# Raw tokens for the step sizes, and a split second output product, in one layer kernel on eight cores

## The chip, the cores and the metric

The kernel runs on the eight cores of one Trainium2 chip, four on each of two dies. Every core runs the same program on its own tokens; nothing is exchanged between cores. The metric is the device time in microseconds of the slowest core. Before the change it is 464.55 us, the median of three runs.

## What is computed

The reference is one layer of a hybrid encoder, for a prompt of 1024 tokens and a sample of 256. The normalised input is projected once; three groups of heads use the projection (windowed attention, a bidirectional state-space scan, attention into a memory); their outputs are joined and projected back; a gated feed-forward network with a short convolution follows.

```
h = rms_norm(x, norm1_w)
q, k, v, z, xbc, dt_raw, mq = jnp.split(h @ w_in, ...)
attn_out = windowed_gqa(q, k, v, attn_sink)          # |i-j| <= 128, 16 heads of 64
ssm_out  = ssd_bidirectional(z, xbc, dt_raw, ...)    # dt = softplus(dt_raw + dt_bias), 2 x 8 values per token
mem_out  = memory_attention(mq, mk, mv)
x = x + jnp.concatenate([attn_out, ssm_out, mem_out], axis=-1) @ w_out
u = dwconv_centred(rms_norm(x, norm2_w) @ w_ffn_up, ffn_conv_w, ffn_conv_b)
gate, up = u[..., :D_FF], u[..., D_FF:]
return x + (jax.nn.silu(gate) * up) @ w_ffn_down
```

## The kernel before

Each core owns 172 tokens; with one neighbour on each side this is a window of 174 columns (`W`). For the scan it works on all tokens of its sequence, laid out as a circle of 1036 columns (`AW`) that is cut in three pieces of 346, 344 and 346 (`CUTS`). Features lie on the 128 partitions, tokens along the free dimension, and the 1024 features are eight blocks `k`.

**Weights** come in chunks of 128 output columns, 118 in all, through a ring of slots that SyncE fills in order. The numbers of chunks run in the order of the program: B and C of the scan, X, V, K, memory, the queries (Q), O1 and O2 (the two halves of the output product, eight chunks each; O2 is the one that takes the windowed attention's output), UP (44 chunks of the feed-forward network, gate and up in turn) and DN (22 chunks).

**Three forms of a product** stand on TensorE. In the *three passes* (`passes`, lines 397 to 399) weights and tokens are each split into a high and a low half of a shorter format, and high x high, high x low, low x high are added. The *whole* product (`whole_pass`, line 414) uses fp32 as it is; the trace shows each such product as two passes. The *halved* product (`halved_passes`, lines 429 and 430) streams the high and the low half of the operand side by side (348 columns) against the high half of the weights, and its high half (174 columns) against their low half. Chunks of this form are in the list `HALVED`: every second chunk from FOLD = UP + 6 on, and all of DN. For each, ScalarE makes the high half (`make_high`, line 1104) and VectorE the low half (`make_low`, line 1632).

**The step sizes** (lines 531 to 538): for each of the three cuts, eight blocks of two split products against 32 and 16 columns of weights (`wdt2`). VectorE scales the result with the tokens' inverse norm (`step_rows`, line 1215, tile `dt_raw`), TensorE turns it into a token-major layout with twelve small products (`dt_tok`, line 545), and VectorE computes the softplus (`step_sizes`, line 1219). In between stand three products of chunk B+1. The sums of squares of the tokens are made earlier by `square_groups` (line 481): products with 32 output rows each, four side by side in four column groups of the array, which `sums` and a product with ones (line 527) then join.

**The ticks**: the loop from V to LAST issues on each engine one tick per step. For the 16 pairs of heads and token tiles a tick `i` holds scores (line 681), a chunk of O1 in eight of the ticks, values of tick i-5 (line 700) and the transposes of tick i-3 (line 689). VectorE masks the scores, makes weights, copies the output of tick i-5 out of PSUM (`output`, line 1507) and the transposed weights (`weights_copy`, line 1502); ScalarE takes the exponentials, scales, and copies its part of the transposed weights (line 1023).

**Behind the ticks** come the eight O2 chunks as whole products. After each, VectorE adds it to the residual (`residual`, line 1515), ScalarE scales the sum for the next product and squares it (`summed`, lines 1075 and 1076), and TensorE adds up the squares with a product with ones (`square_sum`, line 786). Behind the first UP chunk the last two squares follow; ScalarE makes the inverse root `r2`, GpSimd multiplies it with the mask of valid tokens, and VectorE needs it to normalise the UP chunks and to fold it into the operand of FOLD.

Each engine runs its own instructions in the order in which they are written; they wait for one another by counting semaphores. TensorE's results go to eight PSUM banks in turn, and a bank is opened again when its reader has freed it.

Of the kernel before, what the change touches and what calls it, by code (L numbers as in the profile page):

```python
# [85 lines left out]
HIGHS, HALVES_AHEAD = 6, 3  # L86
FOLD = UP + 6
HALVED = list(range(FOLD, DN, 2)) + list(range(DN, NCHUNK))
# [79 lines left out]
def build(nc, ap, out, rows_dram):  # L168
    with ExitStack() as ctx:
# [21 lines left out]
        halves.close()  # L191
        h_raw, h_n = sb("h_raw", [P, 2 * HW + MEM]), sb("h_n", [P, 2, HW])
# [14 lines left out]
        sums, xs = sb("sums", [P, AW], held=one), sb("xs", [P, KC, AW], held=one)  # L207
# [6 lines left out]
        tri, dt_raw = sb("tri", [TW, 4, TW], held=two), sb("dt_raw", [4 * NS, AW], held=two)  # L214
# [5 lines left out]
        wdt, wdt2 = sb("wdt", [P, KC, 2 * NS], held=two), sb("wdt2", [P, KC, 2, 2 * NS], F32R, held=two)  # L220
# [19 lines left out]
        h_sin = sb("h_sin", [P, HW], held=three)  # L240
        rows = sb("rows", [P, 2 * NS, W], held=three)
# [26 lines left out]
        y_out = sb("y_out", [P, 2, OWN], held=five)  # L268
# [119 lines left out]
        with nc.Block() as block:  # L388

            @block.tensor  # L390
            def _(pe):
# [39 lines left out]

                def circle(cols):
                    return (lambda k: a_hi[:, k, cols]), (lambda k: a_lo[:, k, cols])
# [41 lines left out]
                def square_groups(first):  # L475
# [3 lines left out]
                    for j, (a, b) in enumerate(CUTS):  # L479
                        for g in range(4):  # L480
                            m = T.matmul(totals[j][g * GROUP:(g + 1) * GROUP, 0:b - a], mats[:, ONES, 0:GROUP], xs[:, first + g, a:b],  # L481
                                         start=(first == 0), stop=(first == 4))
# [61 lines left out]
                for i in range(2 + NO):  # L544
                    m = T.matmul(ps[0:tile_rows(i), 2 * NS * i:2 * NS * (i + 1)], dt_raw[:, tile_columns(i)], cv[0:4 * NS, PAIR:PAIR + 2 * NS], start=True, stop=True)
# [250 lines left out]
                for c in range(UP, DN):  # L796
                    if c < FOLD:
                        whole_product(c, own_x, (lambda k: pe.wait_ge(S["x1_scaled"], k + 1)) if c == UP else None)
                    elif c in HALVED:
                        pe.wait_ge(S["low_half"], HALVED.index(c) + 1)  # L800
                        ps = banks.open(pe, ("proj", c, 0))
                        for k in range(KC):
                            if c == FOLD:
                                pe.wait_ge(S["folded_low"], k + 1)
                            m = halved_passes(ps, c, k, folded2(k), W, k == 0, k == KC - 1)
                        m.then_inc(S["filled"], 1)
                        chunk_done[c] = ("filled", len(banks.uses))
                    else:
                        whole_product(c, folded, by="act")
                    if c == UP:  # L810
                        square_sum(KC - 2)
# [1204 lines left out]
```

## Time and profile before

| | |
|---|---|
| runs before | 464.55 us median (464.43 to 465.0) |
| profiled execution | 464.76 us; span of its slowest core, core 5, 463.0 us; cores 460.2 to 463.0 us |
| busy share of the span | TensorE 98%, VectorE 68%, ScalarE 52%, GpSimd 16% |
| granted clock of TensorE, mean of the core | 0.996 on cores 1, 4, 5 and 6; 0.999 to 1.000 on the others |
| DMA | 72.26 MB, 156 GB/s |

The trace shows, for each engine, every instruction with its start and its length, and what ended the idle time before it.
### The profile page before, as it was taken

To read this page: it belongs to the slowest core of one execution; us is meant where nothing else is said; L and a number is where in the kernel's file an instruction comes from. 1 tells how busy PE (TensorE), PEld (TensorE's weight loads), DVE (VectorE), ACT (ScalarE), POOL (GpSimd) and SP (SyncE) were. 2 spreads that over 40 slices of the span, in tenths; PEclk is the share of its full clock that TensorE was granted. 3 is DMA by queue.
4 is the path that set the end of the run, shared out by engine and by line. 5 is a ranking of instruction groups with operands and counts; after the bars stand their busy time and mean duration, and the time that the engine had idled before them with its cause. 6 is when DMAs were issued, how large, how long until landed. Compare 5 with 4: busy or idle time off the path is not lost.

```text
span 463.0 us, 8677 instructions; the slowest of 8 cores (460.2 to 463.0 us)
## 1 busy us (share of the span) xinstructions
PE 451.6 (98%) x3161; PEld 421.5 (91%) x3161; DVE 316.8 (68%) x724; ACT 241.2 (52%) x526; POOL 74.4 (16%) x120
## 2 busy tenths in 40 slices
PE   3999999999999999999999999999999999999997
PEld 3977999999999889998988768999999999999997
DVE  1866689489864787765688686115777777789571
ACT  3855135532540665764376676225656566686530
POOL 0217054222352500061201000000000000000110
PEclk9999999999999999999999999999999999999999
DMA  7955011110955535673424212556777786878720
GB/s 209 317 170 151 2 45 47 45 47 2 287 148 210 186 110 164 193 201 125 136 93 138 90 50 65 158 196 200 217 235 223 241 236 236 228 231 241 271 76 23
DMA packets 20169, 72.26 MB, mean 156 GB/s; under 512 B 2572, under 2 KB 2972, under 8 KB 20000
## 3 DMA queue, kind: packets, MB, share of 16 engines
q1 hardware_dynamic: 18576, 66.61, 45.8%
q0 software_dynamic: 1552, 5.10, 4.3%
q8 instruction: 25, 0.41, 0.3%
q14 instruction: 16, 0.13, 0.1%
HBM read 70.99 MB, written 0.72 MB: 155 GB/s over the span
## 4 chain that ended last, share of the span: by engine, by line
PE 94%; DMA 3%; DVE 1%; ACT 1%; SPq 1%; issue 0%
PE banks L414 35%; PE banks L429 13%; PE banks L397 6%; PE banks L398 6%; PE banks L399 6%; PE banks L430 6%; DMA xs<-in_x 3%; PE banks L681 3%; PE banks L572 2%; PE banks L700 2%; PE banks L689 2%; PE banks L537 2%; PE banks L555 1%; PE banks L446 1%; PE banks L457 1%; PE banks L481 1%
## 5 line engine op out<-in xcount | busy, mean ns | idle before, releaser
L414 PE MATMUL banks<-acts_f,w_all 128*128 128x174 f32 (+1 forms) x1040 | 172.4, 320 | 0.0
L414 PEld LDWEIGHTS banks<-acts_f,w_all 128*128 128x128 f32 x1040 | 159.9, 190 | 5.6 <-issue 2.2
L429 PE MATMUL banks<-acts,high_of 128*128 128x344 f32 (+1 forms) x328 | 92.0, 357 | 0.0
L397 PE MATMUL banks<-acts,w_hi 128*128 128x346 f32 (+3 forms) x192 | 64.2, 334 | 0.8 <-DVE acts L1163 0.8
L398 PE MATMUL banks<-acts,w_hi 128*128 128x346 f32 (+3 forms) x192 | 62.7, 327 | 0.0
L399 PE MATMUL banks<-acts,w_lo 128*128 128x346 f32 (+3 forms) x192 | 62.7, 326 | 0.0
L429 PEld LDWEIGHTS banks<-acts,high_of 128*128 128x128 f32 x328 | 61.7, 188 | 0.0
L430 PE MATMUL banks<-acts,w_lo 128*128 128x174 f32 (+1 forms) x240 | 58.3, 243 | 0.0
L1104 ACT ACTIVATE high_of<-w_all 128x1024 fp32r<-128x1024 f32 x41 | 42.6, 1049 | 11.5 <-PE banks L430 11.5
L430 PEld LDWEIGHTS banks<-acts,w_lo 128*128 128x128 f32 x240 | 45.8, 191 | 0.0
L1632 DVE TENSOR_TENSOR w_lo<-w_all,high_of 128x1024 fp32r<-128x1024 f32 x30 | 36.7, 1224 | 9.9 <-ACT high_of L1104 9.9
L397 PEld LDWEIGHTS banks<-acts,w_hi 128*128 128x128 f32 x192 | 36.8, 191 | 2.7 <-DVE acts L1163 1.2
L1201 DVE SCALAR_TENSOR_TENSOR c_out<-c_in,cv,c_out 128x1034 f32<-128x1034 f32 x24 | 35.4, 1476 | 4.5 <-ACT c_out L892 3.9
L398 PEld LDWEIGHTS banks<-acts,w_hi 128*128 128x128 f32 x192 | 36.8, 192 | 0.4
L399 PEld LDWEIGHTS banks<-acts,w_lo 128*128 128x128 f32 x192 | 36.7, 191 | 0.3
L1110 ACT ACTIVATE u_raw<-banks 128x174 f32<-128x174 f32 x38 | 12.1, 317 | 31.0 <-PE banks L430 26.4
L1837 POOL DMA_DIRECT2D out<-y_out x7 | 3.8, 547 | 139.8 <-DVE y_out L1668 139.8
L430 PE MATMUL banks<-acts,w_hi 128*128 128x172 f32 x88 | 21.4, 243 | 0.0
L962 ACT ACTIVATE h_sq<-h_raw 128x174 f32<-128x174 f32 (+2 forms) x18 | 7.0, 388 | 23.2 <-PE banks L460 13.5
L1484 DVE CUSTOM_DVE_ANT_0 acts_f<-banks,acts_f 87x348 f32<-87x348 f32 x32 | 17.2, 573 | 2.4 <-PE banks L681 2.4
L1701 POOL TENSOR_TENSOR w_lo<-w_all,w_hi 128x1024 fp32r<-128x1024 f32 x7 | 17.9, 2565 | 4.0 <-ACT w_hi L842 3.9
L1012 ACT ACTIVATE acts_f<-acts_f 87x349 f32<-87x349 f32 x32 | 18.3, 574 | 0.0
(236 smaller groups left out, 723.2 us busy)
## 6 DMA issues: line engine op xcount, KB each, us to landing
w_all<-in_weights SPq DMA_DIRECT2D x118, 512.0 KB, 4.4
xs<-in_x SPq DMA_DIRECT2D x8, 518.0 KB, 13.7
rows<-scratch_rows POOLq DMA_DIRECT2D x1, 1392.0 KB, 9.8
m_raw<-in_mem POOLq DMA_DIRECT2D x8, 128.0 KB, 5.8
x<-in_x POOLq DMA_DIRECT2D x1, 696.0 KB, 7.6
out<-y_out POOLq DMA_DIRECT2D x7, 86.0 KB, 4.0
rope<-in_rope POOLq DMA_DIRECT2D x1, 430.0 KB, 3.9
mats<-in_mats SPq DMA_DIRECT2D x1, 256.0 KB, 14.2
```

The source lines that it names most:

```text
L397: T.matmul(o, w_hi[:, c % RING, j], h, start=first, stop=False)
L398: T.matmul(o, w_hi[:, c % RING, j], l, start=False, stop=False)
L399: return T.matmul(o, w_lo[:, c % RING, j], h, start=False, stop=final)
L414: return T.matmul(o, w_all[:, slot(c), j * P:(j + 1) * P], moving, start=first, stop=final)
L429: T.matmul(ps[:, 0:2 * width], high_half(c)[:, j], both, start=first, stop=False)
L430: return T.matmul(ps[:, 0:width], low_half(c)[:, j], both[:, 0:width], start=False, stop=final)
L1012: A.activation(sm[:, i % SM, r], sm[:, i % SM, r], ACT.Exp, bias=nm[:, i % SM, r:r + 1], scale=-1.0, accum_out=row_sum[:, i % SM, r:r + 1] ...
L1104: A.activation(high_half(c).rearrange("p k n -> p (k n)"), w_all[:, slot(c)], ACT.Copy).then_inc(S["high_half"], 1)
L1201: v.scalar_tensor_tensor(dst, src[:, t:t + n], cv[:, CT + 6 * u + t:CT + 6 * u + t + 1], dst, ALU.mult, ALU.add).then_inc(S["conv"], 1)
L1484: v.tensor_tensor_reduce(out=sm[:, s, r, 1:], in0=ps[0:TW, 0:KT], in1=mask[:, t], scale=-(DH ** -0.5), scalar=n_sink[:, 2 * b + r:2 * b + ...
L1632: v.tensor_tensor(low_half(c).rearrange("p k n -> p (k n)"), w_all[:, slot(c)], high_half(c).rearrange("p k n -> p (k n)").bitcast(FP32), ...
L1701: g.tensor_tensor(w_lo[:, c % RING].rearrange("p k n -> p (k n)"), w_all[:, c % RING], w_hi[:, c % RING].rearrange("p k n -> p (k n)").bit ...
```

## The change

**Step sizes.** The raw tokens `xs` get a place of their own (their squares are now written to `x_sq`), and the step sizes are fp32 products of the raw tokens. VectorE multiplies the norm's weight into `wdt2` ahead of them; GpSimd fills its 16 spare columns with zeros. Block `k` writes the 32 rows of column group `k % 4`, so there are eight products per cut. The four groups are added by the later small product `dt_tok`, whose operand `dt_raw` now has 128 rows where it had 32.

**Output product.** The O2 chunks join `HALVED`. The attention output goes, as a high half by ScalarE (`output_high`) and a low half by VectorE (`output`), into a new tile `o2`. `make_high` and `make_low` for O2 start four chunks ahead (`OUTPUTS_AHEAD`): for the first four in the last four ticks, for the rest one after each `summed` and `residual`. A residual is now two adds. The eight products of the squares become two rounds of four in column groups (`group_sums`); ScalarE copies the four partial sums (`x1_parts`), and one product with ones joins them in the middle of the second UP chunk (`total_of_groups`).

```diff
-HIGHS, HALVES_AHEAD = 6, 3
+HIGHS, HALVES_AHEAD, OUTPUTS_AHEAD = 6, 3, 4
-HALVED = list(range(FOLD, DN, 2)) + list(range(DN, NCHUNK))
+HALVED = list(range(O2, UP)) + list(range(FOLD, DN, 2)) + list(range(DN, NCHUNK))
...
+                def halved_product(c, both, part_ready=None):
+                    pe.wait_ge(S["low_half"], HALVED.index(c) + 1)
+                    ps = banks.open(pe, ("proj", c, 0))
+                    for k in range(KC):
+                        if part_ready is not None:
+                            part_ready(k)
+                        m = halved_passes(ps, c, k, both(k), W, k == 0, k == KC - 1)
+                    m.then_inc(S["filled"], 1)
...
-                        both, high_only = (ps[0:4 * NS, 0:b - a], wdt2[:, k].rearrange("p r h -> p (r h)"), a_hi[:, k, a:b]), (ps[0:2 * NS, 0:b - a], wdt2[:, k, 0], a_lo[:, k, a:b])
-                        for step in (both, high_only) if k == 0 else (high_only, both):
-                            m = T.matmul(*step, start=(k == 0 and step is both), stop=(k == KC - 1 and step is both))
+                        m = T.matmul(ps[k % 4 * GROUP:(k % 4 + 1) * GROUP, 0:b - a], wdt2[:, k], xs[:, k, a:b], start=(k < 4), stop=(k >= 4))
...
-                def square_sum(m_):
-                    pe.wait_ge(S["x1_sq"], m_ + 1)
-                    return T.matmul(square_sums[:, 0:W], mats[:, ONES], x1_sq[:, m_], start=(m_ == 0), stop=(m_ == KC - 1))
+                def group_sums(first):
+                    pe.wait_ge(S["x1_sq"], first + 4)
+                    for g in range(4):
+                        m = T.matmul(square_sums[g * GROUP:(g + 1) * GROUP, 0:W], mats[:, ONES, 0:GROUP], x1_sq[:, first + g], start=(first == 0), stop=(first == 4))
+                    return m
+                def total_of_groups(k):
+                    if k == KC // 2:
+                        pe.wait_ge(S["x1_parts"], 1)
+                        T.matmul(square_sums[:, 0:W], mats[:, ONES], x1_parts[:, :], start=True, stop=True).then_inc(S["square_sums"], 1)
...
-                    whole_product(c, place_whole, (lambda k: banks.freed(pe, ("o", 2 * k + 1))) if c == O2 else None)
-                    if c == O2 + 2:
+                    halved_product(c, lambda k: o2[:, k], (lambda k: banks.freed(pe, ("o", 2 * k + 1))) if c == O2 else None)
+                    if c == O2 + 6:
                         square_sums = banks.open(pe, "x1_ms", "act")
-                        square_sum(0).then_inc(S["filled"], 1)
-                    if c > O2 + 2:
-                        square_sum(c - O2 - 2)
+                        group_sums(0).then_inc(S["filled"], 1)
...
-                A.activation(wdt2[:, :, 0], wdt[:, :, :], ACT.Copy).then_inc(S["wdt"], 1)
...
+                def output_high(i):
+                    b, t = i // 2, i % 2
+                    ps = banks.take(act, ("o", i))
+                    A.activation(o2[:, b, t * TW:(t + 1) * TW], ps[:, 0:TW], ACT.Copy).then_inc(S["o_high"], 1)
...
+                    if i >= VALUES:
+                        output_high(i - VALUES)
                     if 0 <= i - TURNS < PAIRS:
                         weights_copy(i - TURNS)
+                    if c + OUTPUTS_AHEAD >= LAST:
+                        make_high(O2 + c + OUTPUTS_AHEAD - LAST)
...
                     summed(m_)
+                    if m_ + OUTPUTS_AHEAD < KC:
+                        make_high(O2 + m_ + OUTPUTS_AHEAD)
...
-                    v.tensor_copy(place_whole(b)[:, t * TW:(t + 1) * TW], ps[:, 0:TW]).then_inc(banks.free(("o", i)), 1)
+                    dve.wait_ge(S["o_high"], i + 1)
+                    v.tensor_tensor(o2[:, b, W + t * TW:W + (t + 1) * TW], ps[:, 0:TW], o2[:, b, t * TW:(t + 1) * TW].bitcast(FP32),
+                                    ALU.subtract).then_inc(banks.free(("o", i)), 1)
...
+                    if c in HALVED:
+                        v.tensor_tensor(x1[:, m_], ps[:, W:2 * W], x1[:, m_], ALU.add).then_inc(S["second_half"], 1)
+                        dve.wait_ge(S["second_half"], m_ + 1)
...
                     if 0 <= i - TURNS < PAIRS:
                         weights_copy(i - TURNS)
+                    if c + OUTPUTS_AHEAD >= LAST:
+                        make_low(O2 + c + OUTPUTS_AHEAD - LAST)
 
                 for c in range(O2, UP):
                     residual(c)
+                    if c + OUTPUTS_AHEAD < UP:
+                        make_low(c + OUTPUTS_AHEAD)
```

Three places show the order of instructions. The first is TensorE at the step sizes, behind chunk C+1 (`wdt2` holds the weights, `acts` the split tokens, `xs` the raw ones). Before, the first rows of 48:

```order
L398 MATMUL banks<-acts,w_hi 128x178
L399 MATMUL banks<-acts,w_lo 128x178
L537 MATMUL banks<-acts,wdt2 32x346
L537 MATMUL banks<-acts,wdt2 16x346 x2
L537 MATMUL banks<-acts,wdt2 32x346
```

After, all of them and the start of the next product:

```order
L404 MATMUL banks<-acts,w_hi 128x178
L405 MATMUL banks<-acts,w_lo 128x178
L552 MATMUL banks<-xs,wdt2 32x346 x8
L552 MATMUL banks<-xs,wdt2 32x344 x8
L552 MATMUL banks<-xs,wdt2 32x346 x8
L403 MATMUL banks<-acts,w_hi 128x346
L404 MATMUL banks<-acts,w_hi 128x346
```

The 48 split products of 32 and 16 output rows have become 24 of 32 rows; nothing else moved on TensorE here.

The second is VectorE at the end of the ticks: L1507, after it L1537, is `output`, L1502 and L1525 are `weights_copy`, L1515 and L1549 the residual (in the changed file L1547 is the added half), L1530 is `make_low`. Before:

```order
L1494 RECIPROCAL acts_f<-acts_f 87x2
L1496 TENSOR_SCALAR acts_f<-acts_f 87x348
L1507 COPY acts_f<-banks 128x87
L1502 COPY acts_f<-banks 116x261
L1515 TENSOR_TENSOR x1<-banks,x1 128x174
L1507 COPY acts_f<-banks 128x87
L1502 COPY acts_f<-banks 116x261
L1507 COPY acts_f<-banks 128x87 x2
L1515 TENSOR_TENSOR x1<-banks,x1 128x174 x8
```

After:

```order
L1517 RECIPROCAL acts_f<-acts_f 87x2
L1519 TENSOR_SCALAR acts_f<-acts_f 87x348
L1537 TENSOR_TENSOR o2<-banks,o2 128x87
L1525 COPY acts_f<-banks 116x261
L1530 TENSOR_TENSOR w_lo<-w_all,high_of 128x1024
L1549 TENSOR_TENSOR x1<-banks,x1 128x174
L1537 TENSOR_TENSOR o2<-banks,o2 128x87
L1525 COPY acts_f<-banks 116x261
L1530 TENSOR_TENSOR w_hi<-w_all,high_of 128x1024
L1537 TENSOR_TENSOR o2<-banks,o2 128x87
L1530 TENSOR_TENSOR w_lo<-w_all,high_of 128x1024
L1537 TENSOR_TENSOR o2<-banks,o2 128x87
```

The four first low halves now stand between the last copies of the ticks and ahead of the residuals; the first of them is ahead of the last `weights_copy`.

The third is ScalarE behind the ticks: L1075 and L1076, after it L1103 and L1104, are `summed`; L1041 is `output_high`, L1036 `make_high`. Before:

```order
L1023 ACTIVATE acts_f<-banks 116x261 x2
L1075 ACTIVATE acts_f<-x1,cv 128x174
L1076 ACTIVATE x1_sq<-x1 128x174
L1075 ACTIVATE acts_f<-x1,cv 128x174
L1076 ACTIVATE x1_sq<-x1 128x174
```

After:

```order
L1041 ACTIVATE o2<-banks 128x87
L1036 ACTIVATE high_of<-w_all 128x1024
L1103 ACTIVATE acts_f<-x1,cv 128x174
L1104 ACTIVATE x1_sq<-x1 128x174
L1036 ACTIVATE high_of<-w_all 128x1024
L1103 ACTIVATE acts_f<-x1,cv 128x174
L1104 ACTIVATE x1_sq<-x1 128x174
L1036 ACTIVATE high_of<-w_all 128x1024
```

After each of the first four `summed` there is now a high half, for the chunk four ahead.

## Rows read from the trace of the kernel before

**Rows 1.** The page: the chain that ended last, by engine
```profile
PE 94%; DMA 3%; DVE 1%; ACT 1%; SPq 1%; issue 0%
```

**Rows 2.** Waits of TensorE: us in total, times, longest us
```profile
PE banks L397 <- DVE acts L1163: 0.8, 2, 0.5
...
PE banks L689 <- ACT acts_f L1017: 0.2, 1, 0.2
```

**Rows 3.** The cores: span and mean granted clock
```profile
core 1: 462.3 us, clock 0.996
...
core 7: 460.5 us, clock 1.000
```

**Rows 4.** Busy time by stretch, 55 to 61 us, profiled core
```profile
core 5: us, PE busy (x) PEld busy (x) DVE busy (x) ACT busy (x) POOL busy (x), PEclk, DMA share, GB/s
55.00:61.00 6.00, 6.00 (x28) 6.00 (x29) 5.17 (x14) 2.71 (x3) 0.00 (x0) 0.72 0.02 4
```

**Rows 5.** The chain in order of time: start us, length us, what
```profile
31.39 1.88 PE banks L481 x24
34.78 1.78 PE banks L527 x6
37.87 7.56 PE banks L537 x48
53.04 1.94 PE banks L545 x24
...
60.06 0.16 PE banks L397
```

**Rows 6.** Timeline of VectorE: start us, length us; in brackets the idle time before
```profile
46.26 1.80 DVE L1215 TENSOR_TENSOR dt_raw<-banks,rstd 32x346 f32<-32x346 f32 x3
...
53.08 0.52 DVE L1183 TENSOR_TENSOR c_in<-banks,rstd 128x344 f32<-128x344 f32 x1 [1.75 <-PE banks L399]
55.02 0.19 DVE L1225 TENSOR_TENSOR v<-banks,dt_bias 87x32 f32<-87x32 f32 x1 [1.43 <-PE banks L545]
...
72.00 0.52 DVE L1183 TENSOR_TENSOR c_in<-banks,rstd 128x346 f32<-128x346 f32 x1 [0.68 <-PE banks L399]
```

**Rows 7.** The chain in order of time, output product and feed-forward network
```profile
298.75 2.37 PE banks L414 x16
301.11 0.29 PE banks L786 x2
...
328.93 2.39 PE banks L414 x16
333.45 2.39 PE banks L414 x16
```

**Rows 8.** Timeline of VectorE in the ticks, a tick with a chunk of O1
```profile
264.30 0.25 DVE L1507 COPY acts_f<-banks 128x87 f32<-128x87 f32 x1 [1.36 <-PE banks L700]
```

**Rows 9.** Groups of instructions by form: busy us, mean ns of one, idle before
```profile
L1104 ACT ACTIVATE high_of<-w_all 128x1024 fp32r<-128x1024 f32 x41 | 42.6, 1049 | 11.5 <-PE banks L430 11.5
...
L1632 DVE TENSOR_TENSOR w_lo<-w_all,high_of 128x1024 fp32r<-128x1024 f32 x30 | 36.7, 1224 | 9.9 <-ACT high_of L1104 9.9
...
L1515 DVE TENSOR_TENSOR x<-banks,x 128x174 f32<-128x174 f32 x16 | 5.3, 334 | 18.0 <-PE banks L414 18.0
```

**Rows 10.** Timeline of ScalarE, end of the ticks and output product
```profile
288.52 0.39 ACT L1023 ACTIVATE acts_f<-banks 116x261 f32<-116x261 f32 x1 [1.50 <-PE banks L689]
...
294.13 0.44 ACT L1075 ACTIVATE acts_f<-x,cv 128x174 f32<-128x174 f32 x1 [4.02 <-DVE x L1515]
294.48 0.33 ACT L1076 ACTIVATE x_sq<-x 128x174 f32<-128x174 f32 x1
```

**Rows 11.** Timeline of TensorE, last attention values and first O2 chunks
```profile
289.85 1.31 PE L700 MATMUL banks<-acts_f,v_tok 116*64 116x87 f32 x24
291.09 7.36 PE L414 MATMUL banks<-acts_f,w_all 128*128 128x174 f32 x48
```

**Rows 12.** Timeline of VectorE, the last folded low halves
```profile
323.14 1.08 DVE L1641 TENSOR_TENSOR acts<-acts_f,acts 128x174 fp32r<-128x174 f32 x4
```

More of the change, by code:

```diff
@@ L206, in build @@
         one = ExitStack()
-        sums, xs = sb("sums", [P, AW], held=one), sb("xs", [P, KC, AW], held=one)
+        sums, x_sq = sb("sums", [P, AW], held=one), sb("x_sq", [P, KC, AW], held=one)
         one.close()
@@ L213, in build @@
         v1, v2, v3, v4, a_tok = (sb(n, [TW, 2 + NO, 2 * NS], held=two) for n in ("v1", "v2", "v3", "v4", "a_tok"))
-        tri, dt_raw = sb("tri", [TW, 4, TW], held=two), sb("dt_raw", [4 * NS, AW], held=two)
+        tri, dt_raw = sb("tri", [TW, 4, TW], held=two), sb("dt_raw", [P, AW], held=two)
         c_near = sb("c_near", [P, NG, W + 2 * HALO], held=two)
@@ L219, in build @@
         cs_rows = sb("cs_rows", [2 * NS, W], held=two)
-        wdt, wdt2 = sb("wdt", [P, KC, 2 * NS], held=two), sb("wdt2", [P, KC, 2, 2 * NS], F32R, held=two)
+        wdt, wdt2 = sb("wdt", [P, KC, 2 * NS], held=two), sb("wdt2", [P, KC, GROUP], held=two)
         m_raw = sb("m_raw", [P, MS, MEM], held=two)
@@ L240, in build @@
         h_sin = sb("h_sin", [P, HW], held=three)
+        over = ExitStack()
+        o2 = sb("o2", [P, KC, 2 * W], F32R, held=over)
+        over.close()
         rows = sb("rows", [P, 2 * NS, W], held=three)
@@ L267, in build @@
         gate, up = sb("gate", [P, 3, OWN], held=five), sb("up", [P, 3, OWN], held=five)
-        y_out = sb("y_out", [P, 2, OWN], held=five)
+        y_out, x1_parts = sb("y_out", [P, 2, OWN], held=five), sb("x1_parts", [P, W], held=five)
         five.close()
@@ L544, in _ @@
                 for i in range(2 + NO):
-                    m = T.matmul(ps[0:tile_rows(i), 2 * NS * i:2 * NS * (i + 1)], dt_raw[:, tile_columns(i)], cv[0:4 * NS, PAIR:PAIR + 2 * NS], start=True, stop=True)
+                    m = T.matmul(ps[0:tile_rows(i), 2 * NS * i:2 * NS * (i + 1)], dt_raw[:, tile_columns(i)], cv[:, PAIR:PAIR + 2 * NS], start=True, stop=True)
                 m.then_inc(S["filled"], 1)
@@ L799, in _ @@
                     elif c in HALVED:
[L800 to L807, printed above, removed]
+                        halved_product(c, folded2, (lambda k: pe.wait_ge(S["folded_low"], k + 1)) if c == FOLD else None)
@@ L1121, in ffn @@
                     if c == UP + 1:
+                        act.wait_ge(S["x1_groups"], 1)
+                        A.activation(x1_parts[:, :], banks.tensor[:, banks.by_name["x1_ms"] % Banks.COUNT, 0:W], ACT.Copy, scale=1.0 / GROUP).then_inc(S["x1_parts"], 1)
                         act.wait_ge(S["square_sums"], 1)
@@ L1214, in step_rows @@
                         ps = banks.take(dve, ("dt", j))
-                        v.tensor_tensor(dt_raw[:, a:b], ps[0:4 * NS, 0:b - a], rstd[0:4 * NS, a:b], ALU.mult).then_inc(banks.free(("dt", j)), 1)
+                        v.tensor_tensor(dt_raw[:, a:b], ps[:, 0:b - a], rstd[:, a:b], ALU.mult).then_inc(banks.free(("dt", j)), 1)
                         banks.freed(dve, ("dt", j))
@@ L1502, in weights_copy, with make_low @@
                     v.tensor_copy(pt[:, i % 2, 1], ps[0:KPART, 0:KPARTS * TW]).then_inc(banks.free(("pt", i, 1)), 1)
+                def make_low(c):
+                    dve.wait_ge(S["high_half"], HALVED.index(c) + 1)
+                    v.tensor_tensor(low_half(c).rearrange("p k n -> p (k n)"), w_all[:, slot(c)],
+                                    high_half(c).rearrange("p k n -> p (k n)").bitcast(FP32), ALU.subtract).then_inc(S["low_half"], 1)
                 def output(i):
@@ L1682, in _ @@
                 g.memset(beyond[:], 0.0).then_inc(S["beyond"], 1)
+                g.memset(wdt2[:, :, 2 * NS:], 0.0).then_inc(S["wdt"], 1)
                 pool.wait_ge(S["x_hi"], 4)
```

38 lines of the change are left out of this document (18 added, 20 removed).

## Prediction, made before the changed kernel was run

> **What bounds the kernel now.** Read first the chain that ended last, by engine: TensorE carries 94% of it [rows 1]. Then ask what TensorE waits for: after its start it names two waits, 0.8 us on VectorE's token halves and 0.2 us on ScalarE's attention weights [rows 2]. So the span is the sum of TensorE's own instructions, and an edit is worth what it takes off TensorE's queue, less the waits that it opens there. Third, the clock: core 1 is one of four cores with a mean of 0.996, core 7 ran at full speed [rows 3]. On the profiled core the loss lies in one place: between 55 and 61 us the granted clock averages 0.72 [rows 4], that is 1.2 instead of 2.4 GHz for some 3.4 us, just behind the twelve small dt_tok products of 53.04 to 54.98 [rows 5]. It costs 0.28 x 6 = 1.7 us.
>
> **Part 1, the step sizes.** Before, dt takes 48 one-pass products in a row, 7.56 us [rows 5]. After, there are 24 fp32 products on raw tokens, each of 32 output rows, four of them in four column groups. Their price is in the trace: the square groups are the same form (32 rows, 346 columns, fp32), and twelve take 1.88 us. So 24 take 3.76 us, and 7.56 - 3.76 = **3.8 us** come off the queue. If nothing ran side by side, a full-width fp32 product of that length would be the price, 1.78 / 3 = 0.59 us, and 24 would take 14.2; the square groups exclude that, as twelve at 0.59 would be 7.1 us where 1.88 are seen. These rows say 3.8 times for four groups. The Trainium skill ("TensorE: Matmul & The Clock Gate", section "Measured speedup vs the span model") gives 2.38 times for three column tiles and 3.07 for four row tiles; by 3.07, an estimate, the 24 would take 4.6 us and the whole forecast would come out 0.9 us later. The trace is nearer, so 3.76 stays.
>
> What surrounds it costs nothing: the wdt product takes the place of a subtraction on VectorE, a copy on ScalarE and a wait before the squares go, a memset on GpSimd stands in front of a wait. All are done before dt starts at 37.87.
>
> Does the cut stay? Three covers. (a) dt_tok needs VectorE's dt_raw, which ends at 46.26 + 1.80 = 48.06 [rows 6]. TensorE now gets there after dt and two products of 24 passes of 0.16 us [rows 5]: 37.87 + 3.76 + 7.7 = 49.3. Cover 1.2 us; dt_raw on 128 partitions has the same columns and so the same time. (b) The convolutions behind must follow, as they free TensorE's banks. VectorE waits there for TensorE at 53.08 (1.75 us), 55.02 (1.43) and 72.00 (0.68) [rows 6], 3.86 us in all: it can come forward by the whole 3.8. (c) From there on, each link (tokens, states, memory) was released by TensorE or VectorE and moves along.
>
> dt_tok keeps its 16 columns; its operand now fills 128 rows instead of 32. I leave the clock's fall as it was.
>
> **Part 2, gains of the output product.** A whole chunk takes 2.37 us. In the FFN the halved chunk's time is the distance of two whole ones less one of them: 333.45 - 328.93 - 2.39 = 2.13 us [rows 7]. Eight chunks: 8 x 0.24 = 1.9 us. The eight square sums are 0.29 each, 2.3 in all; after, two rounds of four in column groups (0.29 each, 0.35 with the change of width) and one closing product, 1.0. Gain 1.3, together **3.2 us**, if TensorE needn't wait.
>
> **Part 2, what it adds elsewhere.** In each of 16 ticks ScalarE gets a copy of 87 columns (about 0.25 us, as VectorE's of that size), VectorE's copy becomes a subtraction of like length that now waits for ScalarE: behind it in VectorE's queue stand the weights copy and the next mask. By the program order VectorE falls up to 0.9 us behind in the second tick without a product. But in each third tick it waits 1.36 us for TensorE [rows 8] and catches up. TensorE takes what these ticks deliver a tick or two later, so I cost this at nothing; without that cover it is 0.9 us per cycle of three ticks, five cycles.
>
> The end is another matter. Eight make_high (1.05 us) and eight make_low (1.22) [rows 9] come in, and in VectorE's order the first make_low stands ahead of the last weights copy. Step by step, in times of before: ScalarE's copy at 288.52 [rows 10], then make_high to 289.85; make_low 289.9 to 291.05; residual, output, weights copy, done at 291.9. TensorE's last attention values, the second half of the 1.31 us from 289.85 [rows 11], were to start at 290.45 and need that copy: **first wait, 1.45 us**. VectorE goes on with three more low halves and two outputs until 295.5; TensorE runs chunk O2 from 292.55 to 295.0, with 0.1 us of wait for the last output.
>
> Now a ring: residual (two dependent adds of 0.33 us [rows 9]), ScalarE's scaling and square (0.44 and 0.33 [rows 10]), make_high 1.05, make_low 1.22, and only then the next residual. Durations add to 3.7 us; queued instructions start some 0.1 before the last one's end, so I take 3.6. TensorE's chunk is 2.13. Four rounds from 295.5 give low halves 4 to 7 at 299.2, 302.8, 306.4 and 310.0. TensorE has its stock of four and reaches chunks 4 to 7 at 301.4, 303.5, 305.7 and 308.9 (behind the first group sums): **waits of 0.7 and 1.1 us** before the last two. The product ends at 310.0 + 2.13 = 312.1. Before, it ended with its square sums at 291.09 + 8 x 2.37 + 6 x 0.29 = 311.8. The up projection then starts 0.3 us later, but carries 0.35 + 0.3 of sums instead of 0.59. So all 3.2 us go into waits, and this stage comes out at 0.3 later to 0.2 earlier; I take **0**. Bounds: 3.2 earlier if the ring did not bind, 1.6 later if a round took 4.0.
>
> What is late next: r2, by 1.2 us, since the closing product stands in the middle of the second up chunk. The last folded half was done at 324.2 [rows 12], and its product starts at 326.8 (328.93 - 2.13). Cover 2.6 us: nothing.
>
> **Sum.** 464.76 (the profiled execution; 463.0 of it are the span) - 3.8 - 0 = 460.96. The median of the runs is 0.2 lower, so **460.7**.
>
> **Rivals.**
> (1) The clock's fall behind dt_tok goes, since TensorE does other work ahead of it and the operand fills more rows. Price: 1.7 us less, 459.0. For: four cores already miss it. Against: all others must miss it too, since the slowest core counts.
> (2) The first wait brings a new fall. For: here the clock fell behind 1.94 us of small products [rows 4, 5], and now small products and 1.45 us of nothing lie together. Price at most 1.7, less where the ring waits anyway: 461.3 to 462.4.
> (3) Part 1's cut is swallowed: VectorE sets the convolution stage, and TensorE waits 3 to 3.8 us there for banks that VectorE has not yet emptied. For: VectorE is the busiest engine behind TensorE. Against: its 3.86 us of waits. 464 to 464.6: no change.
> (4) Slower: falls of the clock at each of the waits, three of them in the last 20 us of the output product. Each costs up to 1.7, and from the third on they outweigh 3.8: 460.7 + 5.1 = 465.8. Against: the ring hides part, and busy chunks lie between.
> (5) The ring doesn't bind, because the queues run ahead of what I assume, and part of the 3.2 us comes through: 457.5 to 459.5.
>
> **How the numbers follow.** Forecast (460.0 to 461.3) 0.5; rival 1 0.1; rival 2 0.18; rival 3 0.08; rival 4 0.04; rival 5 0.1. A measurement can tell about 0.2%, 0.93 us: faster means below 463.6. Forecast and rivals 1, 2 and 5 give faster 0.88; rival 3 is same, 0.08; rival 4 slower, 0.04. The range from 458.8 to 462.9 leaves out rivals 3 and 4 and half of rival 5, some 0.17.
>
> **What would show it.** dt: 24 products in about 3.8 us, and VectorE's waits at the former 53 and 55 us gone. Ticks: TensorE without waits up to the last attention values, then 1.4 us on VectorE's weights copy. Output product: TensorE waits on the low half before chunks 6 and 7, a spacing of make_low near 3.6 us, granted clock 1.0 throughout. Wrong would be: dt over 5 us, waits for banks between 45 and 115 us, rounds below 2.5 us (then faster), or a clock near 0.5 behind 290.

## The result and the profile after

| | kernel before | changed kernel | ratio, 95% interval |
|---|---|---|---|
| measurement of the change | 464.49 us | **484.07 us** (483.93 to 484.24) | 1.0422 [1.0397, 1.0447] |
| second | 464.61 us | 460.31 us | 0.9914 [0.9900, 0.9928] |
| third | 464.49 us | 460.41 us | 0.9916 [0.9901, 0.9932] |
| fourth | 464.25 us | 460.56 us | 0.9920 [0.9907, 0.9934] |
| fifth | 465.08 us | 461.09 us | 0.9913 [0.9895, 0.9931] |

The result on record is slower by 4.2%. The same file, measured four times more, was faster by 0.8 to 0.9%. Now and then, in an execution of these kernels, a few cores run part of the program at a lower granted clock; such executions are left out of the four later ratios, but all four of the first measurement were of this kind, and the fifth medians include some (without them 464.75 and 460.88 us). Of the four executions of the kernel before in the first row, three are those already listed ahead of the prediction (464.55, 464.43 and 465.0 us); one, of 464.1 us, is new.

The profiled execution of the first measurement shows it. Its cores, span and mean granted clock (answering to [rows 3]):

```profile
core 0: 456.7 us, clock 1.000
core 1: 457.3 us, clock 1.000
core 2: 480.4 us, clock 0.938
core 3: 482.5 us, clock 0.935
...
core 6: 480.9 us, clock 0.937
core 7: 481.2 us, clock 0.938
```

Four cores end some 24 us behind the others, and they come in pairs. Busy time by stretch, first of core 3, then of core 0 (the last columns are the granted clock, the DMA share and GB/s):

```profile
core 3: us, PE busy (x) PEld busy (x) DVE busy (x) ACT busy (x) POOL busy (x), PEclk, DMA share, GB/s
312.00:318.00 6.00, 6.00 (x43) 6.00 (x42) 4.26 (x17) 4.43 (x13) 0.54 (x1) 1.00 0.63 212
318.00:324.00 6.00, 6.00 (x37) 6.00 (x36) 5.46 (x13) 4.12 (x7) 0.00 (x0) 0.84 0.66 213
324.00:330.00 6.00, 6.00 (x39) 6.00 (x37) 4.28 (x12) 2.88 (x7) 0.00 (x0) 0.81 0.54 176
468.00:474.00 6.00, 6.00 (x41) 6.00 (x40) 0.03 (x1) 0.00 (x0) 0.54 (x1) 0.81 0.04 15
...
core 0: us, PE busy (x) PEld busy (x) DVE busy (x) ACT busy (x) POOL busy (x), PEclk, DMA share, GB/s
...
318.00:324.00 6.00, 6.00 (x44) 6.00 (x43) 5.27 (x15) 4.25 (x9) 0.00 (x0) 1.00 0.78 227
```

In the up projection, between 318 and 319.5 us, the granted clock of cores 2, 3, 6 and 7 falls to 0.81; on core 3 it comes back at about 477 us, 5 us before the end. Core 0 runs the same program at 1.00. TensorE is busy all the time on both; the fall is no wait. The Trainium skill ("TensorE: Matmul & The Clock Gate", section "Part 1: The HAM clock gate (the "warmup" mystery)") names a current limiter that grants 13/16 of the clock, which is 0.81, to a whole die. The level agrees with the trace. The reach does not: cores 2 and 3 fell while 0 and 1, on the same die, kept 1.00, and here the measurement decides.

**The steps of the prediction, on a core that kept its clock.** Core 0 of the same execution, chain in order of time (start, length), against [rows 5] and [rows 7]:

```profile
24.46 1.88 PE banks L498 x24
...
36.53 3.62 PE banks L552 x48
...
47.95 1.78 PE banks L560 x24
...
307.85 0.43 PE banks L802 x8
...
309.65 0.29 PE banks L808 x2
```

The step sizes (L552) take 3.62 us where they took 7.56 [rows 5]; `dt_tok` is L560, the two kinds of square sums are L802 and L808. Behind `dt_tok` the clock stays. On core 1 `dt_tok` ends at 50.3 us, and the stretch behind it has 1.00 where [rows 4] had 0.72:

```profile
50.00:56.00 6.00, 6.00 (x42) 6.00 (x41) 5.26 (x16) 2.72 (x3) 0.00 (x0) 1.00 0.09 15
```

The waits of TensorE on core 0, against [rows 2] (us in total, times, longest):

```profile
PE banks L403 <- DVE acts L1186: 1.8, 3, 1.0
PE banks L715 <- DVE acts_f L1525: 1.4, 1, 1.4
PE banks L435 <- DVE w_hi L1530: 0.7, 1, 0.7
...
PE banks L435 <- DVE w_lo L1530: 0.4, 1, 0.4
```

L715 is the first wait (the last attention values on the weights copy), the two of L435 are the waits for a low half. The ring shows as VectorE's `make_low` in the output product (in brackets VectorE's idle time before it):

```profile
291.14 1.22 DVE L1530 TENSOR_TENSOR w_lo<-w_all,high_of 128x1024 fp32r<-128x1024 f32 x1 [1.70 <-ACT high_of L1036]
...
294.68 1.22 DVE L1530 TENSOR_TENSOR w_hi<-w_all,high_of 128x1024 fp32r<-128x1024 f32 x1 [1.69 <-ACT high_of L1036]
...
298.23 1.23 DVE L1530 TENSOR_TENSOR w_lo<-w_all,high_of 128x1024 fp32r<-128x1024 f32 x1 [1.70 <-ACT high_of L1036]
...
301.77 1.22 DVE L1530 TENSOR_TENSOR w_hi<-w_all,high_of 128x1024 fp32r<-128x1024 f32 x1 [1.70 <-ACT high_of L1036]
```

One round is 3.54 us, and VectorE stands still for 1.70 of it, waiting for ScalarE's high half.

### The profile page after: what moved, and what is told of

It is laid out like the page before. It is cut to its first block, busy times and chain, and to the rows that moved or that the text cites. A ratio compares the mean times of both kernels' runs of the same rounds, so it can differ in the third digit from the quotient of the medians.

```text
span 482.5 us, 8746 instructions; the slowest of 8 cores (456.7 to 482.5 us)
## 1 busy us (share of the span) xinstructions
PE 469.4 (97%) x3163; PEld 438.0 (91%) x3163; DVE 329.9 (68%) x740; ACT 250.8 (52%) x550; POOL 74.9 (16%) x121
## 4 chain that ended last, share of the span: by engine, by line
PE 90%; DMA 3%; ACT 2%; DVE 2%; issue 1%; SPq 1%; DVEq 0%
PE banks L420 32%; PE banks L435 16%; PE banks L436 6%; PE banks L403 6%; PE banks L404 6%; PE banks L405 6%; DMA xs<-in_x 3%; PE banks L696 2%; PE banks L587 2%; PE banks L715 2%; PE banks L704 2%; PE banks L570 1%; ACT high_of L1036 1%; PE banks L463 1%; PE banks L474 1%
## 5 line engine op out<-in xcount | busy, mean ns | idle before, releaser
L420 PE MATMUL banks<-acts_f,w_all 128*128 128x174 f32 (+1 forms) x912 | 163.3, 337 | 0.0
L420 PEld LDWEIGHTS banks<-acts_f,w_all 128*128 128x128 f32 x912 | 150.7, 202 | 5.8 <-issue 2.5
L435 PE MATMUL banks<-acts,high_of 128*128 128x344 f32 (+1 forms) x328 | 105.4, 398 | 0.0
L435 PEld LDWEIGHTS banks<-acts,high_of 128*128 128x128 f32 x328 | 71.6, 218 | 0.0
L1036 ACT ACTIVATE high_of<-w_all 128x1024 fp32r<-128x1024 f32 x49 | 51.1, 1049 | 16.9 <-PE banks L436 16.9
L436 PEld LDWEIGHTS banks<-acts,w_lo 128*128 128x128 f32 x240 | 53.7, 224 | 0.0
L1530 DVE TENSOR_TENSOR w_lo<-w_all,high_of 128x1024 fp32r<-128x1024 f32 x34 | 41.7, 1225 | 17.1 <-ACT high_of L1036 17.1
L403 PEld LDWEIGHTS banks<-acts,w_hi 128*128 128x128 f32 x192 | 36.2, 189 | 5.0 <-DVE acts L1186 3.6
L404 PEld LDWEIGHTS banks<-acts,w_hi 128*128 128x128 f32 x192 | 36.2, 189 | 0.3
L405 PEld LDWEIGHTS banks<-acts,w_lo 128*128 128x128 f32 x192 | 36.2, 189 | 0.3
L1530 DVE TENSOR_TENSOR w_hi<-w_all,high_of 128x1024 fp32r<-128x1024 f32 x15 | 18.4, 1224 | 8.9 <-ACT high_of L1036 8.9
L1645 DVE TENSOR_TENSOR u_raw<-banks,u_raw 128x174 f32<-128x174 f32 x19 | 6.4, 339 | 25.1 <-ACT u_raw L1131 25.1
L435 PE MATMUL banks<-o,high_of 128*128 128x348 f32 x64 | 18.9, 372 | 0.7 <-DVE w_hi L1530 0.7
L436 PEld LDWEIGHTS banks<-acts,w_hi 128*128 128x128 f32 x88 | 19.5, 222 | 0.0
```

The source lines that it names most:

```text
L403: T.matmul(o, w_hi[:, c % RING, j], h, start=first, stop=False)
L404: T.matmul(o, w_hi[:, c % RING, j], l, start=False, stop=False)
L405: return T.matmul(o, w_lo[:, c % RING, j], h, start=False, stop=final)
L420: return T.matmul(o, w_all[:, slot(c), j * P:(j + 1) * P], moving, start=first, stop=final)
L435: T.matmul(ps[:, 0:2 * width], high_half(c)[:, j], both, start=first, stop=False)
L436: return T.matmul(ps[:, 0:width], low_half(c)[:, j], both[:, 0:width], start=False, stop=final)
```

## Experiments

The first four ask what brings the fall to 0.81: the waits of the halved product (theory A), the halved product itself (B), the step sizes (C) or the square sums in groups (D). Since the time is that of the slowest core, a second number helps to size each part: the mean span of the cores that kept a granted clock of at least 0.999, over all executions without such a fall. These are called full-clock cores below. The number is 460.8 us for the kernel before (all later series) and 457.4 us for the changed kernel (second to fourth measurement). The device time is 1.8 us longer than the span of the slowest core.

### 1. The step sizes alone

```diff
-HALVED = list(range(O2, UP)) + list(range(FOLD, DN, 2)) + list(range(DN, NCHUNK))
+HALVED = list(range(FOLD, DN, 2)) + list(range(DN, NCHUNK))
```

This is the difference from the changed kernel; with it go the whole product and the square sums of before, and the step sizes stay as changed.

> The kernel before with the step-size part of the change alone; the output product and its square sums stay whole. On the cores of the changed kernel whose clock stays at 1.00 the step sizes take 3.62 us in place of 7.56. Theory A (the fall to 0.81 of the granted clock at 318 us comes from the waits that the halved output product makes) and theory B (it comes from the halved product itself) both expect 1.00 to the end on every core and 464.5 - 3.8 = 460.7 us. Theory C (it comes from the step sizes: all cores reach the dense end of the layer in step, since none of them falls behind the step sizes any more) expects 0.81 from about 317 us to the end on some cores, and 480 to 484 us.

**459.45 us**, ratio 0.9893 [0.9877, 0.9909]; every core of the profiled execution at 1.00. No fall to 0.81, against theory C. Full-clock cores: 456.9 us, 3.9 below the kernel before, so the queue lost what was predicted. The time lost 5.1, more than the expected 3.8: another 1.2 came from the clock, as only 1 core span of 32 shows a mean below 0.999 here, against 152 of 344 in the kernel before.

### 2. The output product alone

```diff
-                        m = T.matmul(ps[k % 4 * GROUP:(k % 4 + 1) * GROUP, 0:b - a], wdt2[:, k], xs[:, k, a:b], start=(k < 4), stop=(k >= 4))
+                        for step in (both, high_only) if k == 0 else (high_only, both):
+                            m = T.matmul(*step, start=(k == 0 and step is both), stop=(k == KC - 1 and step is both))
```

> The kernel before with the output-product part of the change alone: halved product, split square sums; the step sizes are the old ones. Theories A and B expect the fall to 0.81 some 4 us later than in the changed kernel, at about 322 us, and 484 to 488 us. Theory C expects 1.00 to the end and what the prediction had for this part, no net change: 464 to 465 us.

**465.09 us**, ratio 1.0014 [1.0005, 1.0024], no fall to 0.81 in ten executions. This speaks against theories A and B for this half by itself. Full-clock cores 461.2 us, 0.4 above the kernel before: as changed, the halving and the split sums cost a little, where the prediction's stage has 0.

### 3. Both parts, without the waits

The high halves of the first four chunks are made three to nine ticks earlier, their low halves two to six, and six chunks instead of four are in stock.

```diff
-HIGHS, HALVES_AHEAD, OUTPUTS_AHEAD = 6, 3, 4
+HIGHS, HALVES_AHEAD = 6, 3
+HIGH_IN, HIGH_AT_END = {8: 0, 11: 1, 14: 2, 17: 3}, {18: 4, 19: 5}
+LOW_IN, LOW_AT_END = {11: 0, 14: 1, 17: 2}, {18: 3, 19: 4, 20: 5}
...
+                    if i in LOW_IN:
+                        make_low(O2 + LOW_IN[i])
                     if i >= VALUES:
                         output(i - VALUES)
...
-                    if c + OUTPUTS_AHEAD < UP:
-                        make_low(c + OUTPUTS_AHEAD)
+                    if c + 6 < UP:
+                        make_low(c + 6)
```

> The changed kernel with the high and low halves of the attention values made earlier, between the last scan steps, so that the wait of 1.44 us ahead of the halved product and the waits of 0.4 and 0.7 us inside it go. TensorE has the same products to do as in the changed kernel. Theory A (the waits bring the fall) expects 1.00 to the end and 457.3 - 1.4 - 0.4 - 0.7 = 454.8 us or a little less. Theory B (the halved product brings it) and theory C (the step sizes) expect 0.81 from about 315 us to the end on some cores, and 478 to 482 us.

**457.09 us**, ratio 0.9839 [0.9824, 0.9855]. The expected 454.8 us are a span (457.3 was one); the full-clock cores here have 454.6. The waits of TensorE on core 4:

```profile
PE banks L507 <- ACT w_hi L856: 5.9, 1, 5.9
PE banks L405 <- DVE acts L1190: 1.2, 2, 0.8
PE banks L589 <- issue: 0.5, 1, 0.5
PE banks L706 <- ACT acts_f L1029: 0.2, 1, 0.2
```

L507 is the wait at the start that every kernel here has. All three waits of the output product are gone, nothing took their place, and no core lost clock (32 core spans of 32 at 0.999 or more). This speaks against B too.

### 4. Whole product, the rest as changed

```diff
-                    halved_product(c, lambda k: o2[:, k], ...)
+                    whole_product(c, place_whole, ...)
```

> The changed kernel with its second output product as whole products again, with the step sizes and the square sums in column groups kept. Theories A and B expect 1.00 to the end and 460.7 us less what the split sums save, 1.3 us: 459.4 to 460.7 us. Theory D (the square sums in column groups bring the fall, as they end just before it) and theory C expect 0.81 from about 318 us to the end on some cores, and 480 to 484 us.

**458.81 us**, ratio 0.9882 [0.9858, 0.9906]; no fall to 0.81, against D. The time lies below the expected 459.4 to 460.7, which did not have the 1.2 us of the clock in experiment 1. In time the split sums alone are worth 0.6 us (459.45 - 458.81), on full-clock cores 0.7 (456.9 - 456.1). The chain of core 4 in order of time, first here:

```profile
301.30 0.43 PE banks L802 x8
...
306.66 0.43 PE banks L802 x8
...
308.47 0.29 PE banks L808 x2
```

The same place with the old sums, in experiment 1:

```profile
303.13 0.30 PE banks L787 x2
...
305.79 0.30 PE banks L787 x2
...
308.45 0.59 PE banks L787 x4
```

The other four sums of experiment 1 have 0.30 each as well. On the chain the sums take 0.43 + 0.43 + 0.29 = 1.15 us, against 6 x 0.30 + 0.59 = 2.39: 1.24 less. So about half of the price came through. A part of the rest shows in the same two chains: the nine chunks from the start of O2 to the first of UP take 21.68 us here (the first seven of them in a row 16.76) and 21.45 in experiment 1. Where the remainder goes was not tried. The output product is also *faster whole than halved* as the change does it: 458.8 against 460.4.

### 5 to 8. The changed kernel again

No single part showed the fall, nor did both without the waits. So the changed file itself was run again, unaltered.

> The changed kernel itself, unaltered, a second time. Neither of its parts alone fell to 0.81, nor did the two together without the waits or without the halved product. Theory G (it takes both parts: the waits of the halved product, met by cores that the new step sizes bring there in step) expects 0.81 from about 318 us to the end on some cores in every execution, as in the first measurement, and 484 us. Theory F (the fall belongs to that one measurement, its chip or its time, and not to the change) expects 1.00 to the end in most executions; the slowest core is then where the undisturbed cores of the first measurement were, at 457 to 458 us, and with the 1.8 us that lie around the span 459 to 460 us.

460.31 us, all five executions between 459.91 and 460.71, no fall to 0.81. Theory G falls.

> The changed kernel itself, unaltered, a third time. Theory F (the fall to 0.81 does not belong to the change) expects what the second measurement had, 459.9 to 460.7 us, with 1.00 from 318 us to the end. Theory H (the change brings the fall only on some chips, and the first measurement was on one of them) expects, on such a chip, 484 us again in every execution while the kernel before stays at 464.6 us.

460.41 us. In the same series the kernel before had one execution of 502.6 us, with the cores of one die at means of 0.89 to 0.94, and the kernel of experiment 9 had one of 529.89 us, with the four cores of one die at a mean of 0.82.

> The changed kernel itself, a fourth time. Theory F (the fall to 0.81 in the first measurement does not belong to the change): 460.3 us, 1.00 from 318 us to the end in most executions. Theory H (it belongs to the change on some chips): 484 us in every execution on such a chip, with the kernel before at 464.6 us beside it.

460.56 us, on the chip on which the fifth measurement was then made:

> The changed kernel itself, a fifth time, since the first measurement and the three later ones differ by 24 us. Theory F (the fall to 0.81 does not belong to the change): 460 to 461 us. Theory H (on some chips it does): on such a chip 484 us in every execution, with the kernel before at 464.6 us beside it.

461.09 us as the median of six. Two of the six had a lower clock of this kind (479.44 and 519.08 us), and so had 4 of 11 executions of the kernel before beside them (481.68 to 538.52 us), while the fourth measurement on this chip had none in 5 and 9. Against theory H, the changed kernel does not fall in every execution on any of the four chips of these series, and the kernel before falls too; on which chip the first measurement was made is not on record. Over all series behind the first the fall hit the kernel before in 6 of 49 executions, the changed one in 2 of 20, the variants in 1 of 39, and it came in bursts. (No trace was kept of these nine executions; their mean clocks and spans show it.) The mildest look like the first measurement: in an execution of the kernel before of 482.46 us two cores show 0.938 and 480.2 and 480.7 us. So the change is not needed for the fall, and theory F fits every later series. As the fall comes now and then, its absence in the 4 to 10 executions of one experiment rules out only a cause that acts in every execution. What made all four executions of the first measurement fall stays open; no run here brings it about at will.

### 9. The first wait gone, the ring kept

```diff
+HIGH_IN = {8: 0, 11: 1, 14: 2, 17: 3}
+LOW_IN, LOW_AT_END = {11: 0, 14: 1, 17: 2}, {18: 3}
```

> The changed kernel with the halves of the first four halved chunks alone made earlier, so that the last attention values wait no longer behind a low half; four are in stock and the ring (residual, scale and square, next high half, next low half) stays as it is. In the changed kernel 1 to 4 of the 8 cores fall to half the clock just behind the wait of 1.44 us, and one of them is the slowest core, 0.7 to 1.5 us behind the rest. If the wait is what brings this fall, all cores stay at 1.00 and the time is 460.3 - 1.4 - 0.7 to 1.5 = 457.4 to 458.2 us; the ring's waits of 0.4 and 0.7 us stay. If the fall comes from the waits of the ring or from something else, cores at 0.996 stay and the time is 460.3 - 1.4 = 458.9 us.

First the place where the changed kernel loses clock. Second measurement, busy time by stretch of core 1 (the last row lies inside the row before it):

```profile
284.00:288.00 4.00, 2.56 (x26) 2.23 (x22) 4.00 (x8) 3.22 (x6) 0.00 (x0) 0.76 0.13 48
288.00:292.00 4.00, 4.00 (x27) 4.00 (x25) 1.98 (x5) 0.97 (x3) 0.60 (x1) 0.81 0.25 39
...
288.00:288.50 0.50, 0.50 (x4) 0.50 (x3) 0.50 (x3) 0.00 (x0) 0.03 (x1) 0.50 0.00 0
```

TensorE stands still for 1.44 us. Some 0.5 us after it starts again the granted clock falls to 0.50, the lower of its two levels, and comes back at 289.5 us; over stretches of 4 us this shows as means of 0.76 and 0.81. (This 0.81 is a mean of 0.50 and 1.00 and not the level of the first measurement.) Over the second to fourth measurement 38 core spans of 112 show a mean near 0.996, and in the three profiled executions all 11 such cores fall at this place. These cores end 0.9 to 1.2 us behind the others. Without the wait, the same stretches of experiment 9, core 0:

```profile
284.00:288.00 4.00, 4.00 (x45) 3.79 (x45) 2.29 (x6) 0.74 (x3) 0.60 (x1) 1.00 0.28 76
288.00:292.00 4.00, 4.00 (x31) 4.00 (x30) 2.17 (x5) 1.66 (x4) 0.00 (x0) 1.00 0.66 186
```

**457.94 us**, and 457.74 without the execution of 529.89 us, ratio 0.9858 [0.9841, 0.9876]; all 24 other core spans are at 0.999 or more. Full-clock cores come 2.0 us earlier: the first wait and, with it, the ring's wait of 0.4, which is no longer among the waits; that of 0.7 is still there. The time falls by 2.7 us (460.41 - 457.74), and what lies beyond the 2.0 is the clock. Without the wait this fall was not seen, but the wait is not enough for it: in the profiled execution of experiment 2 the same wait stands, and no core falls behind it.

### 10. The ring gone, the first wait kept

```diff
+                make_low(O2 + 4)
+                make_low(O2 + 5)
                 for c in range(O2, UP):
                     residual(c)
-                    if c + OUTPUTS_AHEAD < UP:
-                        make_low(c + OUTPUTS_AHEAD)
+                    if c + 6 < UP:
+                        make_low(c + 6)
```

(and the same for the high halves)

> The changed kernel with the first wait left as it is, and with the halves of six chunks in stock when the halved product begins in place of four. The ring then has two rounds more before it binds: the waits of 0.4 and 0.7 us before chunks 6 and 7 go, the first wait of 1.44 us stays with the fall of the clock behind it, and the time is 460.3 - 1.1 = 459.2 us. If the ring does not set the pace, 460.3 us.

**459.60 us**, ratio 0.9897 [0.9879, 0.9914]. The waits of core 1 name the first wait and no low half any more:

```profile
PE banks L715 <- DVE acts_f L1527: 1.4, 1, 1.4
PE banks L403 <- DVE acts L1188: 1.1, 1, 1.1
```

The time falls by 0.8 us instead of 1.1, full-clock cores by 1.5 (to 455.9). The clock gives part of it back: a core that falls behind the first wait now ends 1.5 us behind the full-clock cores on average, where in the changed kernel of the same series it ends 0.9 behind, as the ring's waits there hide part of the loss (in its profiled execution the ring's wait of 0.4 us is gone on cores 1, 2 and 3, which fall, and stands on cores 0 and 5, which do not). More cores fall, too (18 core spans of 32 against 12 of 32).

### 11. Without both waits, again

> The changed kernel with both kinds of wait gone, a second time: 457.1 us as before, and 3.2 us less than the changed kernel measured beside it. Theory H, on a chip where the changed kernel falls to 0.81: this one, at least as dense, falls too and takes 478 to 481 us.

456.94 us, ratio 0.9843 [0.9828, 0.9859]; 3.5 us less than the changed kernel in the same series, and less than both kernels.

### 12. dt_tok on 32 rows

This is experiment 1 with a `dt_tok` that reads the first of the four column groups only, so it leaves out three quarters of every step size's sum.

```diff
-                    m = T.matmul(..., dt_raw[:, tile_columns(i)], cv[:, PAIR:PAIR + 2 * NS], start=True, stop=True)
+                    m = T.matmul(..., dt_raw[0:4 * NS, tile_columns(i)], cv[0:4 * NS, PAIR:PAIR + 2 * NS], start=True, stop=True)
```

> The step-size part alone (as in the first experiment), but the twelve dt_tok products read 32 rows of their operand, as the kernel before does, in place of 128; three quarters of each step size's sum are left out. In the kernel before some of the cores in an execution fall to half the clock just behind dt_tok, and the slowest core is one of them; with the step-size part alone this fall hardly occurs, and the time fell by 5.1 us instead of 3.8. If it is the rows of the operand that decide (rival 1 of the prediction, as it put it), the fall is back here, some cores show 0.996, and the time is 459.45 + 1.3 to 1.7 = 460.8 to 461.2 us. If it is what TensorE does ahead of dt_tok (24 products in four groups in place of 7.56 us of one-pass products), the cores stay at 1.00 and the time is 459.4 us.

**460.60 us**, just under the 460.8 to 461.2 expected from the rows, ratio 0.9916 [0.9902, 0.9929]. The fall is back, in 17 core spans of 40; in the profiled execution its three cores fall at the old place. Core 6, busy time by stretch, and below it core 6 of the changed kernel in the same series (fourth measurement), whose operand fills 128 rows:

```profile
50.00:54.00 4.00, 4.00 (x27) 3.97 (x27) 3.43 (x11) 1.17 (x2) 0.00 (x0) 0.68 0.01 2
54.00:58.00 4.00, 4.00 (x24) 4.00 (x24) 3.72 (x9) 1.55 (x2) 0.00 (x0) 0.89 0.10 24
```

```profile
48.00:52.00 4.00, 4.00 (x39) 4.00 (x39) 3.90 (x9) 0.00 (x0) 0.00 (x0) 1.00 0.00 0
52.00:56.00 4.00, 4.00 (x27) 4.00 (x26) 3.36 (x8) 2.72 (x3) 0.00 (x0) 1.00 0.03 6
```

There all eight cores keep 1.00 behind `dt_tok`. Full-clock cores of this experiment stand at 457.1 us (experiment 1: 456.9); the 0.2 more is about what `dt_tok` itself takes longer on the chain (1.94 against 1.78 us). So some 1.0 of the 1.2 us between the two experiments is the clock's. TensorE is busy throughout, and behind the same twelve products the clock fell on 17 of 40 core spans with 32 rows filled and at most 1 of 32 with 128 (experiment 1).

## Why the prediction was right or wrong

**It was wrong**: 484.07 us against 460.7, beyond the upper end of 462.9. The step that failed is the clock. The sum takes the clock of the kernel before over as it was: it starts from 464.76 us, an execution whose lowest mean clock was 0.996, and adds no term for any other fall ("granted clock 1.0 throughout"). The only fall that the prediction and its rivals know is the one to half, for some 3.4 us at 1.7 us apiece, read from rows 4. In the first measurement four cores of the profiled execution ran at 0.81 from 318 or 319 us almost to the end, which put the slowest core (482.5 us) about 25 us behind the full-clock cores (457.3). No rival had this case, though the kernel before shows it as well (482.46 us). Why it struck in all four executions stays open. That it belongs to the change no run shows: the later measurements give 460.3 to 460.6 us, and 460.9 in the series where executions with the fall are left out.

Against these later measurements, by its own steps:

- **dt 3.8 us off the queue: right.** 3.62 us on the chain where 3.76 was taken, 3.9 us off the full-clock cores, so none of the three covers was used up. The estimate of 4.6 us from the Trainium skill ("TensorE: Matmul & The Clock Gate", section "Measured speedup vs the span model") was further off than the square groups' row.
- **"I leave the clock's fall as it was": wrong.** Rival 1 came true, and by one of its two reasons, that the operand fills more rows; the other, that TensorE does other work ahead of it, is not enough, as experiment 12 has that too and falls. It was worth 1.2 us, priced at 1.7.
- **First wait 1.45 us: right** (1.44), with its cause. Rival 2 came true as well: the clock falls behind that wait, on a third of the core spans, which is also one of the prediction's signs of being wrong ("a clock near 0.5 behind 290"; here it stands at 286 to 289.5 us). The time pays, as an estimate, 0.4 us for it (460.4 - 457.4 = 3.0 between the time and the full-clock mean, against 459.45 - 456.9 = 2.6 in experiment 1); experiment 9 gives 0.7. The rival's price was 1.7 at most, less where the ring waits anyway, and it does (experiment 10).
- **Ring of 3.6 us: right in its pace** (3.54), **mis-sized in its waits**: 0.4 and 0.7 us instead of 0.7 and 1.1. Rival 5 does not come true: the ring binds, as experiment 10 shows.
- **Gain of 3.2 us all lost: right that it is lost, but both sides were mis-sized.** Between the step sizes alone and the version without waits lie 456.9 - 454.6 = 2.3 us, of which the halving is 1.5 (456.1 - 454.6, predicted 1.9) and the sums 0.7 (predicted 1.3). For the halving the chains of core 4 show why: the eight chunks take some 19.2 us whole in experiment 4 (2.40 each, 2.37 was taken) and 17.7 halved in experiment 3 (2.21 each, 2.13 was taken). The waits take back 457.4 - 454.6 = 2.8 us instead of 3.2. So as changed the stage costs 0.5 us (457.4 - 456.9) where the prediction took 0, and "0.3 later" was its upper end without a slower ring.
- **Sum.** -3.9 (dt), -1.2 (clock behind dt_tok), +0.5 (output product), +0.4 (clock behind the first wait): -4.2 us, from 464.6 to 460.4. That the forecast of 460.7 lies near this is luck: the misses have opposite signs, -1.2 on one clock, +0.5 and +0.4 on the stage and on the other.

## What to carry to other kernels

Where a time jumps by several per cent, first set the cores beside each other, by span and granted clock: where two cores run the same program and part at one point with their granted clocks, the clock made the difference, and a repeat costs less than a theory of triggers. A faster form of a product is worth only what its preparation can follow: here the halves of two more chunks in stock, and the first four made earlier, turn a loss of 0.5 us into a gain of 2.3. Here twelve small products on 32 rows, and a pause of 1.44 us, were each followed on part of the cores by a fall of the clock to half; look at the granted clock just behind such places.

## What the runs showed that I had not expected

- The two cores of a pair (0 and 1, 2 and 3, 4 and 5, 6 and 7) fall together, with mean clocks within 0.005 of each other, in all 13 executions with mean clocks of 0.94 or less. In 6 of them the other pair of the die kept its clock; in 7 all four cores of a die fell, in five of these by a different amount for each pair (0.843 and 0.896 in the execution of 519.08 us). The fall comes in bursts: none of 19 executions in one series, 6 of 17 in a later one on the same chip.
- Twelve small products that take less than 2 us make the difference by the rows that their operand fills: with 32 the clock behind them falls on some cores, with 128 hardly ever, and TensorE is busy before and after in both cases.
- In both kernels the slowest core is not a fixed one. Of the core spans of the kernel before, 44% (152 of 344) show a mean below 0.999, and in its profiled execution all four such cores fall behind dt_tok. So nearly every execution (42 of 43) has such a core, and the median pays for it.
